# The state scan of an S5 layer, divided by state pairs between VectorE and GpSimd

### What is the reference?

```python
bu_re = jnp.einsum('blgc,gpc->blgp', u, bb_re)
bu_im = jnp.einsum('blgc,gpc->blgp', u, bb_im)
def combine(e1, e2):
    a1r, a1i, b1r, b1i = e1
    a2r, a2i, b2r, b2i = e2
    return (a1r * a2r - a1i * a2i, a1r * a2i + a1i * a2r,
            a2r * b1r - a2i * b1i + b2r, a2r * b1i + a2i * b1r + b2i)
_, _, h_re, h_im = lax.associative_scan(combine, (ar, ai, bu_re, bu_im), axis=1)
y = (jnp.einsum('gcp,blgp->blgc', c_re, h_re) - jnp.einsum('gcp,blgp->blgc', c_im, h_im) + d_skip * u)
```

### What does the change do?

One set of functions now runs the scan for a slice of the 32 pairs. VectorE calls it for pairs 0 to 21, GpSimd for pairs 22 to 31, with its own scratch tile (rows 8 to 11 of prm). VectorE computes the powers L16 and L32 for all pairs first and signals them (scan_in) by a small copy; then both start. Hd is full at six increments instead of four. ScalarE's copies also wait for GpSimd's states (hst_p). GpSimd's zeroing of wbd and its gather of the cached forget values come after its part of the scan.

```diff
-            e.wait_ge(S("Hd"), 4)
+            e.wait_ge(S("Hd"), 6)
...
+            e.wait_ge(S("scan_in"), B("scan_in") + 1)
+            e.wait_ge(S("S_ev"), NX)
+            scan_states(own, nc.gpsimd, GQ, rq, "hst_p")
+            e.wait_ge(S("hst_p"), B("hst_p") + 1)
+            odd = scan_odd(own, nc.gpsimd, GQ, "hst_p")
             e.wait_ge(S("K_acc"), 8)
+            e.wait_ge(S("k_out"), 32)
             e.wait_ge(S("s_acc"), NX)
+            odd_out(nc.gpsimd, GQ, odd)
             nc.gpsimd.memset(wbd[:, 0:4, :, :], 0.0).then_inc(S("wbd0"), 1)
...
+        GV, GQ = slice(0, 22), slice(22, GP)
+        rq = prm[:, 8:12, :].rearrange("p (a i) g -> p a i g", a=2)
+        def times(own, eng, dst, src, lr, li, tmp):
+            for i in (0, 1):
+                ins = eng.tensor_tensor(tmp[:, :, i], src[:, :, i], lr, ALU.mult)
+            own(ins)
+            own(eng.tensor_tensor(dst, dst, tmp, ALU.add))
+            for i in (0, 1):
+                ins = eng.tensor_tensor(tmp[:, :, i], src[:, :, 1 - i], li, ALU.mult)
+            own(ins)
+            eng.tensor_tensor(dst[:, :, 0], dst[:, :, 0], tmp[:, :, 0], ALU.subtract)
+            own(eng.tensor_tensor(dst[:, :, 1], dst[:, :, 1], tmp[:, :, 1], ALU.add))
+        def pairs(gs):
+            return (Sj[:, 0:NCH, :, gs].rearrange("p (a b) i g -> p a b i g", b=2)[:, :, b] for b in (0, 1))
+        def power(tab, n, gs):
+            return (tab[:, i, gs].unsqueeze(1).to_broadcast([P, n, gs.stop - gs.start]) for i in (0, 1))
+        def scan_states(own, eng, gs, r, done):
+            HC, HQ = NCH // 2, NCH // 4
+            ev, od = pairs(gs)
+            f8r, f8i = power(P9[:, T], HC, gs)
+            times(own, eng, od, ev, f8r, f8i, Hst[:, 33:33 + HC, :, gs])
+            o1, o3 = (Sj[:, 0:NCH, :, gs].rearrange("p (a b) i g -> p a b i g", b=4)[:, :, b] for b in (1, 3))
+            w16r, w16i = power(L16, HQ, gs)
+            times(own, eng, o3, o1, w16r, w16i, Hst[:, 33:33 + HQ, :, gs])
+            l32r, l32i = power(L32, 2, gs)
+            r = r[:, :, :, gs]
+            for j in range(0, NCH, 4):
+                eng.tensor_tensor(r[:, 0], Hst[:, j, :, gs], l32r, ALU.mult)
+                own(eng.tensor_tensor(r[:, 1], Hst[:, j, :, gs], l32i, ALU.mult))
+                own(eng.tensor_tensor(r[:, 0], r[:, 0], Sj[:, j + 3, :, gs], ALU.add))
+                eng.tensor_tensor(Hst[:, j + 4, 0, gs], r[:, 0, 0], r[:, 1, 1], ALU.subtract)
+                own(eng.tensor_tensor(Hst[:, j + 4, 1, gs], r[:, 0, 1], r[:, 1, 0], ALU.add))
+            h4, h2 = (Hst[:, 0:NCH, :, gs].rearrange("p (a b) i g -> p a b i g", b=4)[:, :, b] for b in (0, 2))
+            eng.tensor_tensor(h2[:, :, 0], h4[:, :, 0], w16r, ALU.mult)
+            eng.tensor_tensor(o3[:, :, 0], h4[:, :, 1], w16i, ALU.mult)
+            eng.tensor_tensor(h2[:, :, 1], h4[:, :, 1], w16r, ALU.mult)
+            own(eng.tensor_tensor(o3[:, :, 1], h4[:, :, 0], w16i, ALU.mult))
+            own(eng.tensor_tensor(h2, h2, o1, ALU.add))
+            own(eng.tensor_tensor(h2[:, :, 1], h2[:, :, 1], o3[:, :, 1], ALU.add))
+            eng.tensor_tensor(h2[:, :, 0], h2[:, :, 0], o3[:, :, 0], ALU.subtract).then_inc(S(done), 1)
+        def scan_odd(own, eng, gs, done):
+            ev, od = pairs(gs)
+            f8r, f8i = power(P9[:, T], NCH // 2, gs)
+            he, ho = (Hst[:, 0:NCH, :, gs].rearrange("p (a b) i g -> p a b i g", b=2)[:, :, b] for b in (0, 1))
+            eng.tensor_tensor(ho[:, :, 0], he[:, :, 0], f8r, ALU.mult)
+            eng.tensor_tensor(od[:, :, 0], he[:, :, 1], f8i, ALU.mult)
+            eng.tensor_tensor(ho[:, :, 1], he[:, :, 1], f8r, ALU.mult).then_inc(S(done), 1)
+            own(eng.tensor_tensor(od[:, :, 1], he[:, :, 0], f8i, ALU.mult))
+            own(eng.tensor_tensor(ho, ho, ev, ALU.add))
+            return ho, od
+        def odd_out(eng, gs, odd):
+            ho, od = odd
+            hodd = Hd[:, :, gs, 0:NCH].rearrange("p i g (a b) -> p i b a g", b=2)
+            eng.tensor_tensor(hodd[:, 1, 1], ho[:, :, 1], od[:, :, 1], ALU.add).then_inc(S("Hd"), 1)
+            eng.tensor_tensor(hodd[:, 0, 1], ho[:, :, 0], od[:, :, 0], ALU.subtract).then_inc(S("Hd"), 1)
...
+            own(V.memset(Hst[:, 0, :, :], 0.0))
+            sh = [P, 2, GP]
+            for dst, src in ((L16, P9[:, T]), (L32, L16)):
+                sr, si = (src[:, i, :].unsqueeze(1).to_broadcast(sh) for i in (0, 1))
+                V.tensor_tensor(rt[:, 0], src[:, :, :], sr, ALU.mult)
+                own(V.tensor_tensor(rt[:, 1], src[:, :, :], si, ALU.mult))
+                V.tensor_tensor(dst[:, 0], rt[:, 0, 0], rt[:, 1, 1], ALU.subtract)
+                own(V.tensor_tensor(dst[:, 1], rt[:, 0, 1], rt[:, 1, 0], ALU.add))
+            V.tensor_copy(soft[:, 0:1], mv[:, 0:1]).then_inc(S("scan_in"), 1)
+            e.wait_ge(S("scan_in"), B("scan_in") + 1)
             e.wait_ge(S("prm_ev"), 2)
             e.wait_ge(S("S_ev"), NX)
 
...
-            HC = NCH // 2
-            ev, od = (Sj[:, 0:NCH].rearrange("p (a b) i g -> p a b i g", b=2)[:, :, b] for b in (0, 1))
-            full = [P, HC, GP]
-            f8r, f8i = (P9[:, T, i, :].unsqueeze(1).to_broadcast(full) for i in (0, 1))
-            tmp = Hst[:, 33:33 + HC]
-            for i in (0, 1):
-                ins = V.tensor_tensor(tmp[:, :, i], ev[:, :, i], f8r, ALU.mult)
-            own(ins)
-            own(V.tensor_tensor(od, od, tmp, ALU.add))
-            for i in (0, 1):
-                ins = V.tensor_tensor(tmp[:, :, i], ev[:, :, 1 - i], f8i, ALU.mult)
-            own(ins)
-            V.tensor_tensor(od[:, :, 0], od[:, :, 0], tmp[:, :, 0], ALU.subtract)
-            own(V.tensor_tensor(od[:, :, 1], od[:, :, 1], tmp[:, :, 1], ALU.add))
...
+            scan_states(own, V, GV, rt, "hst")
             e.wait_ge(S("hst"), B("hst") + 1)
-
...
             e.wait_ge(S("K_acc"), 8)
             e.wait_ge(S("k_out"), 32)
             e.wait_ge(S("s_acc"), NX)
             V.tensor_copy(Hd[:, :, :, NCH:NJ], h0[:, :, :, :].rearrange("p i b g -> p i g b"))
-            hodd = Hd[:, :, :, 0:NCH].rearrange("p i g (a b) -> p i b a g", b=2)
-            V.tensor_tensor(hodd[:, 1, 1], ho[:, :, 1], od[:, :, 1], ALU.add).then_inc(S("Hd"), 1)
-            V.tensor_tensor(hodd[:, 0, 1], ho[:, :, 0], od[:, :, 0], ALU.subtract).then_inc(S("Hd"), 1)
+            odd_out(V, GV, odd)
 
...
             e.wait_ge(S("hst"), B("hst") + 1)
+            e.wait_ge(S("hst_p"), B("hst_p") + 1)
             e.wait_ge(S("K_acc"), 8)
```

More of the change, by code:

```diff
@@ L150, in program @@
                   "fin_std": ("s_prm", 1), "fin_m": ("K_ev", 8), "fin_s": ("K_acc", 8), "fin_y": ("m_val", 20),
-                  "fin_z": ("h_T", 1), "feps": ("wf", 1), "prp": ("cc", 2), "hst": ("cc", 3), "scan_end": ("cc", 4)}
+                  "fin_z": ("h_T", 1), "feps": ("wf", 1), "prp": ("cc", 2), "scan_in": ("m_low", 12), "hst_p": ("m_lo", 8), "hst": ("cc", 3), "scan_end": ("cc", 4)}
         sems = {}
@@ L1469, in s_dve @@
-            V.tensor_tensor(L16[:, 0], rt[:, 0, 0], rt[:, 1, 1], ALU.subtract)
-            own(V.tensor_tensor(L16[:, 1], rt[:, 0, 1], rt[:, 1, 0], ALU.add))
-            HC = NCH // 2
-            ev, od = (Sj[:, 0:NCH].rearrange("p (a b) i g -> p a b i g", b=2)[:, :, b] for b in (0, 1))
-            full = [P, HC, GP]
-            f8r, f8i = (P9[:, T, i, :].unsqueeze(1).to_broadcast(full) for i in (0, 1))
-            tmp = Hst[:, 33:33 + HC]
-            for i in (0, 1):
-                ins = V.tensor_tensor(tmp[:, :, i], ev[:, :, i], f8r, ALU.mult)
@@ L1478, in s_dve @@
-            own(ins)
-            own(V.tensor_tensor(od, od, tmp, ALU.add))
-            for i in (0, 1):
-                ins = V.tensor_tensor(tmp[:, :, i], ev[:, :, 1 - i], f8i, ALU.mult)
-            own(ins)
-            V.tensor_tensor(od[:, :, 0], od[:, :, 0], tmp[:, :, 0], ALU.subtract)
-            own(V.tensor_tensor(od[:, :, 1], od[:, :, 1], tmp[:, :, 1], ALU.add))
-            l16r, l16i = (L16[:, i].unsqueeze(1).to_broadcast(sh) for i in (0, 1))
-            V.tensor_tensor(rt[:, 0], L16[:, :], l16r, ALU.mult)
@@ L1487, in s_dve @@
[L1487 to L1519, removed]
@@ L1520, in s_dve @@
-            e.wait_ge(S("hst"), B("hst") + 1)
[L1522 to L1527, removed]
+            scan_states(own, V, GV, rt, "hst")
@@ L1528, in s_dve @@
+            e.wait_ge(S("hst"), B("hst") + 1)
+            odd = scan_odd(own, V, GV, "scan_end")
             e.wait_ge(S("K_acc"), 8)
```

### Where does the old version spend its time?

How to read it: one execution, slowest core, us unless ns; L and a number is a source line. 1 busy time by engine, 2 the same in 40 slices (tenths; PEclk the granted TensorE clock), 3 DMA queues, 4 the chain that set the end, 5 groups by cost and what they waited for, 6 DMA issues and landing times.

```text
span 3191.8 us, 40837 instructions
## 1 busy us (share of the span) xinstructions
PE 2998.0 (94%) x16417; PEld 2287.6 (72%) x16417; DVE 1381.7 (43%) x2187; ACT 885.4 (28%) x1292; POOL 355.8 (11%) x300
## 2 busy tenths in 40 slices
PE   6999999878888888997999999999999999999997
PEld 2676667644755555886788888888888888888876
DVE  4332222458143343686343344333443344333668
ACT  2221112253142233454322122221222222221224
POOL 1100000170021102121100000000000000010120
PEclk9999999889698889998999999999999999999999
DMA  9766767347589999764222222222222222223352
GB/s 330 252 180 202 200 200 221 79 50 227 132 281 352 337 358 374 270 195 137 82 79 86 85 82 79 86 81 85 85 80 86 79 86 80 85 90 95 99 165 86
DMA packets 249905, 497.63 MB, mean 156 GB/s; under 512 B 48708, under 2 KB 59188, under 8 KB 247980
## 3 DMA queue, kind: packets, MB, share of 16 engines
q1 hardware_dynamic: 239188, 456.38, 45.5%
q0 software_dynamic: 10528, 38.64, 4.1%
HBM read 473.54 MB, written 21.37 MB: 155 GB/s over the span
## 4 chain that ended last, share of the span: by engine, by line
PE 55%; DVE 3%; issue 1%; ACT 1%; DMA 0%; DVEq 0%; ACTq 0%
PE ps L328 8%; PE ps L330 8%; PE ps L329 8%; PE ps L323 7%; PE ps L324 7%; PE ps L325 7%; PE ps L332 4%; PE ps L333 4%; DMA raw<-in_w_down 0%; DVE yt L2547 0%; DVE yt L2758 0%; DVE yt L2537 0%; DVE yt L2696 0%; DVE yt L2695 0%; PE ps L2455 0%
## 5 line engine op out<-in xcount | busy, mean ns | idle before, releaser
L295 DVE TENSOR_TENSOR wlo<-raw,whi 128x1024 fp32r<-128x1024 f32 x361 | 452.1, 1255 | 853.5 <-ACT whi L290 853.1
L290 ACT ACTIVATE whi<-raw 128x1024 fp32r<-128x1024 f32 x361 | 380.9, 1056 | 1157.5 <-PE ps L333 1040.6
L323 PE MATMUL ps<-xhi,whi 128*128 128x512 f32 x1344 | 527.7, 393 | 4.9 <-DVE kT L2904 1.5
L325 PE MATMUL ps<-xhi,wlo 128*128 128x512 f32 x1344 | 523.6, 390 | 0.0
L324 PE MATMUL ps<-xlo,whi 128*128 128x512 f32 x1344 | 523.4, 389 | 0.0
L328 PE MATMUL ps<-whi,rhi 128*128 128x512 f32 x960 | 376.6, 392 | 5.3 <-DVE rsm L2682 3.9
L330 PE MATMUL ps<-wlo,rhi 128*128 128x512 f32 x960 | 374.7, 390 | 0.0
L329 PE MATMUL ps<-whi,rlo 128*128 128x512 f32 x960 | 374.5, 390 | 0.0
L323 PEld LDWEIGHTS ps<-xhi,whi 128*128 128x128 f32 x1344 | 252.6, 188 | 75.7 <-issue 21.0
L325 PEld LDWEIGHTS ps<-xhi,wlo 128*128 128x128 f32 x1344 | 252.6, 188 | 53.1
L324 PEld LDWEIGHTS ps<-xlo,whi 128*128 128x128 f32 x1344 | 252.7, 188 | 51.4
(11 more groups left out here) (563 smaller groups left out, 3708.1 us busy)
## 6 DMA issues: line engine op xcount, KB each, us to landing
pg<-in_cache_k SPq DMA_DIRECT2D x128, 512.0 KB, 7.8
pg<-in_cache_v SPq DMA_DIRECT2D x128, 512.0 KB, 5.7
raw<-in_w_up SPq DMA_DIRECT2D x128, 512.0 KB, 3.7
raw<-in_w_down SPq DMA_DIRECT2D x128, 512.0 KB, 3.8
adr<-in_w_ada SPq DMA_DIRECT2D x127, 512.0 KB, 6.0
raw<-in_w_in SPq DMA_DIRECT2D x64, 512.0 KB, 5.8
raw<-in_w_o SPq DMA_DIRECT2D x49, 512.0 KB, 5.2
ring<-in_w_ada SPq DMA_DIRECT2D x33, 512.0 KB, 7.1
```

Of the source, the lines that this page charges most:

```text
L290: nc.scalar.activation(whi[gl % NW][:, :, :], rawt(g)[:, :, :], ACT.Copy).then_inc(S("w_hi"), 1)
L295: nc.vector.tensor_tensor(wlo[gl % NW][:, :, :], rawt(g)[:, :, :], whi[gl % NW][:, :, :].bitcast(F32), ALU.subtract).then_inc(S("w_lo"), 1)
L323: nc.tensor.matmul(acc[:, :], hw[:, k2, n], hi[:, k, :], start=st, stop=False)
L325: mm = nc.tensor.matmul(acc[:, :], lw[:, k2, n], hi[:, k, :], start=False, stop=en)
```

### What were the times without the change?

| What | Value |
|---|---|
| Profiled execution, its span | 3193.97 us, 3191.8 us |
| Busy in the span: TensorE, VectorE, ScalarE, GpSimd | 94%, 43%, 28%, 11% |
| VectorE's 16 serial steps (L1506 to L1510) | 766.05 to 781.75 us, 0.98 us each |
| VectorE signals hst (end of L1519) | 786.99 us |
| Store of the table, kpad_d from Kst | issued 783.20 us, lands 4.0 us later |
| Loads Mb from kpad_d | median 2.7 us from issue to landing |
| TensorE idle ahead of L1035, ahead of L1252 | 7.13 us, 4.30 us |
| Granted TensorE clock, 766 to 783, 783 to 790, 790 to 798, 798 to 830 us | 1.00, 0.59, 0.71, 0.50 |

### Did it help?

New time over old: 1.0043, so close to no change.

The kernel with the scan divided takes 3210.34 us (median of seven runs, 3204.49 to 3214.85) against 3197.56 us for the kernel before in the same seven rounds: a ratio of 1.0043, 95% interval 1.0033 to 1.0053. The prediction was 3191.5 us, with 3201 us as the upper end of its range. The profiled execution took 3207.89 us, its span is 3206.0 us.

The account below looks back on a forecast made before the run. Hd's filling was taken to bound the outputs: full at 791.3 us, 7 us sooner, but table loads landing at 793.5 to 794 us cap the gain at about 5 us. Forecast 3191.5 us, range 3186 to 3201.

Parts of the forecast that it names:

- The path: Scan stage: output matmuls wait for Hd, VectorE's last write ends 0.21 us before the first, and a shift reaches the end.
- The forecast clock: Output matmuls: TensorE still idles over 6 us ahead of them, so no better clock than the present 0.50.
- the two sides balance: Divided scan: GpSimd's 10 pairs end about 790.5 us, VectorE's 22 near 790.7 us, so Hd is full at 791.3 us.
- wide work to the states: GpSimd's part of the scan: large operations for 10 pairs, up to the states, estimated at 14.4 us.
- 17 us of serial steps: GpSimd's part of the scan: 80 serial operations of 10 or 20 elements, estimated at 17 us.
- odd states: Last part of GpSimd's chain in the scan, for its 10 pairs, estimated at 7 us.
- VectorE's saving: VectorE's scan without 10 of 32 pairs: near 8 us of wide work and about 1.3 us from 16 serial steps.
- The forecast of a slower end: GpSimd's tiny strided operations cost 0.4 us, not 0.2: chain ends near 806 us, kernel about 3204 us; chance of slower 0.15.
- capped the gain: First output also needs eight of 24 table loads, landing at 793.5 to 794 us, which limits the gain to about 5 us.

### Why was the prediction wrong?

**The main cause.** VectorE and GpSimd shut each other out while both read two operands from SBUF, the memory on the chip that holds the tiles of the scan. GpSimd's 10 pairs take 60 us beside VectorE and hold the output matmuls back; VectorE's 22 pairs are done 14 us before them. With VectorE made to wait until GpSimd's chain was nearly through, the same GpSimd operations took 38.6 us instead of 55.6 us. With VectorE's multipliers read from PSUM, the memory into which TensorE writes, its products and serial steps had at most one input in SBUF; GpSimd's chain then took 52.5 us instead of 60.0 us with the same instructions, and the kernel 7.6 us more than the undivided one instead of 12.8 us.

**The path was right.** The prediction said that Hd sets the start of the outputs and that a shift there reaches the end. The stage from the copy of h, just ahead of the scan, to the first output matmul took 49.7 us before and 49.7 (all pairs back on VectorE), 55.2 (multipliers in PSUM), 62.7 (divided) and 82.0 us (one engine after the other) in the changed kernels; against the kernel before in their own rounds these took 0.8 us less and 7.6, 12.8 and 37.4 us more (the last from one run). From that matmul to the end of the span it was always 2389 to 2393 us. The forecast clock was right as well: the outputs ran at the lower of TensorE's two clock levels in the divided kernel too, a granted share of 0.50 being 1.2 GHz, and four output matmuls take 1.13 us, as before.

**The step that failed is "the two sides balance".** It set GpSimd's chain at some 39 us, 14.4 us of wide work to the states, 17 us of serial steps and 7 us for the odd states, and let it run beside VectorE as if alone. It took 60.0 us, as follows (us).

| Part of GpSimd's chain | predicted | alone | beside VectorE |
|---|---|---|---|
| wide work ahead of the serial steps and behind them, to the states | 14.4 | 15.9 | 23.3 |
| 16 serial steps | 17 | 20.05 | 29.6 |
| odd states and their writes | 7 | 7.0 | 7.0 (VectorE mostly done) |
| the chain | some 39 | 43 (added up) | 60.0 |

The alone figures are from the run with the engines in turn (758.15 to 769.74 and 789.79 to 794.05 us for the first line), that of the odd states from the divided kernel, where VectorE's scan was over by then. The prices were 4 us too low, most of it in the serial steps, 1.25 us each where 1.06 was assumed. The missing 17 us are the other engine's. Nothing in the sum asked what VectorE would do at the same moment. GpSimd's prices came from rows of the kernel before in which VectorE was idle or read an input from PSUM. Two of these products show it, the first with VectorE nearly idle, the second beside VectorE's products with an input in PSUM:

```profile
668.06 3.85 POOL L717 TENSOR_TENSOR ytmp<-cc,P 128x2048 f32<-128x2048 f32 x1
...
705.13 3.86 POOL L717 TENSOR_TENSOR ytmp<-cc,P 128x2048 f32<-128x2048 f32 x1
...
705.68 0.41 DVE L1332 TENSOR_TENSOR Xn<-ps,bb 128x256 f32<-128x256 f32 x1
```

So the trace from before showed the two engines at full speed side by side only where VectorE read an input from PSUM, which its part of the divided scan doesn't.

**Both sides pay, in two ways.** Where both work on wide tiles they take turns: in the first two joins GpSimd needs 18.4 us instead of 11.6 us, and VectorE 18.0 us although it has only 22 of 32 pairs, where it took 15.5 us for all of them before (750.57 to 766.05 us, 0.7 us for a power among it). Where GpSimd does tiny operations beside wide ones of VectorE, GpSimd pays: its first twelve serial steps, beside VectorE's serial steps, take 1.33 us each, its last four, beside VectorE's wide products and sums, 13.7 us together. VectorE pays little there: 12.4 us for that stretch (787.58 to 799.98), 12.2 us alone. One product of 20 elements waited out a sum of 1,408 elements and took 1.69 us instead of 0.23.

The Trainium skill has the rule, in SBUF — State Buffer, section "SBUF: two separate sides": VectorE and GpSimd share one pair of ports as an exclusive lock, which a VectorE operation with two SBUF inputs takes against a GpSimd operation that reads SBUF, and the loser waits for the whole instruction. The trace agrees: VectorE's two products take 1.69 us with one operand in PSUM and 2.39 or 3.75 us with both in SBUF.

**VectorE's saving was lost to the same collisions.** The prediction took 8 us of wide work and 1.3 us of serial steps off its chain (by the price that it named, 2.36 us for 2,048 elements, 7,680 elements are 8.85 us, not 8). It measured 46.1 us from its first product to its last write (753.86 to 799.98) where the whole 32 pairs took 47.8 us (750.57 to 798.40): 1.7 us. Undisturbed, the forecast would have held: with the engines in turn the 22 pairs took 40.6 us, and its first five operations, which still met GpSimd's last ones, took 8.2 us of them, where 5.0 us is the price of such operations undisturbed. What is left, 37.4 us, is 9.7 us less than the 47.1 us that all pairs took before without the power.

**The forecast of a slower end named the right place for the wrong reason.** The prediction said that the kernel ends slower, near 3204 us, if GpSimd's tiny operations cost 0.4 us instead of 0.2. They averaged 0.34 us. But their own price is 0.22 us (206 to 231 ns alone); the rest is waiting for VectorE.

**What stays open.** With an undisturbed chain of 43 us from the start at 751.6 us that the prediction had, GpSimd would have filled Hd near 794.6 us, some 4 us sooner than VectorE alone did. That is worked out, not run: no kernel here took the collisions of the sums away. The prediction also capped the gain by the first eight loads of the kernel table, which it had landing at 793.5 to 794 us; that could not be seen, since Hd came later in every kernel.

### What carries over to other kernels?

Work moved from VectorE to GpSimd does not simply run beside VectorE if both have two operands in SBUF: count on more than the larger of the two engines' times, up to their sum. The first two joins took 18.4 us here, where GpSimd alone needs 11.6 us and VectorE, by an estimate from its undisturbed rows, 10.8 us. Before dividing an elementwise chain, ask of each VectorE operation in the same window how many of its inputs lie in SBUF; small constants put in PSUM gave back 7.5 of the 13.0 us that the stage had lost, without touching GpSimd. The worst partner here for a chain of tiny dependent GpSimd operations was a VectorE that ran wide ones, since a tiny one can wait for a whole wide one: four serial steps took 13.7 us instead of 5.0 us.

### What was not expected of the hardware?

A GpSimd product of 20 elements costs 0.23 us and one of 160 elements 0.54 us alone, so a dependent step of five tiny operations takes 1.25 us, against 0.98 us for VectorE with 32 pairs and 0.90 us with 22 (811.73 less 810.83 us in the run with the engines in turn). Ten pairs fewer are worth only 0.08 us a serial step to VectorE, 1.3 us in all; GpSimd ran with ten pairs alone, so its gain from fewer is not shown.

Nor was it expected that the place of a multiplier of a few dozen elements decides whether a product of 704 elements is disturbed: with GpSimd at work beside it, a pair of them took 1.69 us with the multiplier in PSUM and 2.39 or 3.75 us with it in SBUF.
